# A delta-rule scan's state update as four per-head VectorE operations in place of a scaling and an add of full width

**Trace summary.** One profiled execution on the slowest core, in us unless ns is written; L12 is line 12 of the kernel. 1 busy time (PEld: TensorE's weight loads), 2 busy tenths in 40 slices (PEclk: granted clock), 3 DMA queues, 4 the chain that ended last, 5 costly groups with the idle time before them and its releaser, 6 DMA issues.

```text
span 1474.6 us, 34923 instructions; the slowest of 8 cores (1467.8 to 1474.6 us)
## 1 busy us (share of the span) xinstructions
PE 1274.2 (86%) x13032; PEld 791.4 (54%) x13116; DVE 875.6 (59%) x1534; ACT 697.4 (47%) x1350; POOL 415.6 (28%) x520
## 2 busy tenths in 40 slices
PE   3777799988799987999967759999887999889998
PEld 3444344566478876544433533446645778764443
DVE  1457599353855556535593767973556656663556
ACT  2457797545144443322234778964442544432220
POOL 1124211052545443200032440003435454421000
PEclk9899899999899999999988989999998999999999
DMA  9912566171000004476415127023400000065562
GB/s 189 196 29 45 59 81 81 29 86 17 1 17 18 17 3 74 67 120 83 52 26 86 25 31 100 1 33 44 58 1 16 3 18 17 19 100 70 74 86 115
DMA packets 83029, 80.60 MB, mean 55 GB/s; under 512 B 7856, under 2 KB 75568, under 8 KB 82864
## 3 DMA queue, kind: packets, MB, share of 16 engines
q0 software_dynamic: 62656, 58.04, 30.0%
q1 hardware_dynamic: 20208, 20.31, 4.5%
HBM read 125.62 MB, written 10.75 MB: 92 GB/s over the span
## 4 chain that ended last, share of the span: by engine, by line
PE 64%; DVE 14%; issue 8%; ACT 7%; DMA 3%; POOL 2%; DVEq 0%; SPq 0%; ACTq 0%; POOLq 0%
PE pp L892 9%; PE pp L797 5%; PE pp L495 5%; PE pp L803 5%; PE pp L883 4%; PE pp L577 3%; PE ps L614 3%; DVE arena L1286 3%; DMA x<-xin 3%; DVE arena L1294 3%; PE ps L892 3%; PE pp L659 2%; DVE scr L1477 2%; PE pp L641 2%; PE pp L928 2%
## 5 line engine op out<-in xcount | busy, mean ns | idle before, releaser
L1099 ACT ACTIVATE arena<-pp 128x1024 bf16<-128x1024 f32 x160 | 161.4, 1023 | 19.7 <-PE pp L577 13.2
L892 PE MATMUL pp<-hT,wr 128*128 128x512 bf16 x580 | 138.6, 379 | 0.6
L1286 DVE TENSOR_TENSOR arena<-pp,arena 128x512 f32<-128x512 f32 (+2 forms) x121 | 79.0, 653 | 91.0 <-ACT arena L1248 84.6
L1477 DVE RECIPROCAL scr<-ps 64x512 f32<-64x512 f32 x32 | 107.4, 3355 | 29.7 <-PE ps L614 29.2
L1248 ACT ACTIVATE arena<-pp 128x512 f32<-128x512 f32 x74 | 44.2, 597 | 150.6 <-PE pp L892 150.6
L577 PE MATMUL pp<-arena 100*128 100x512 bf16 x320 | 98.6, 391 | 9.4 <-ACT arena L1099 3.6
L1297 DVE TENSOR_REDUCE arena<-scr 128x8 f32<-128x768 f32 (+2 forms) x68 | 50.5, 743 | 81.1 <-ACT scr L1126 75.9
L614 PE MATMUL ps<-arena 128*128 128x512 bf16 x308 | 93.8, 384 | 1.6 <-issue 0.4
L892 PEld LDWEIGHTS pp<-hT,wr 128*128 128x128 bf16 x592 | 57.9, 98 | 69.4
L1829 POOL DMA_DIRECT2D wr<-w_in x32 | 28.8, 903 | 200.6 <-PE pp L883 94.6
L495 PE MATMUL pp<-hT,wr 128*128 128x512 bf16 x303 | 71.9, 392 | 6.2 <-ACT hT L985 4.5
(11 more groups left out here) (364 smaller groups left out, 3084.7 us busy)
## 6 DMA issues: line engine op xcount, KB each, us to landing
wr<-w_in POOLq DMA_DIRECT2D x28, 1024.0 KB, 12.9
wm<-w_mod POOLq DMA_DIRECT2D x16, 512.0 KB, 5.7
wr<-w_br POOLq DMA_DIRECT2D x6, 1024.0 KB, 12.6
wr<-w_mod POOLq DMA_DIRECT2D x4, 1024.0 KB, 25.5
x<-xin SPq DMA_DIRECT2D x8, 512.0 KB, 26.9
wr<-w_o POOLq DMA_DIRECT2D x4, 1024.0 KB, 14.2
y<-x SPq DMA_DIRECT2D x8, 512.0 KB, 2.6
nckv<-arena SPq DMA_DIRECT2D x16, 128.0 KB, 1.7
```

Of the source, the lines that this page charges most:

```text
L892: x = pe.matmul(out=gl[:], lhsT=wgp[:, kc, (oc_ % 4) * 128:(oc_ % 4 + 1) * 128], rhs=hT[:, kc, hf * 512:(hf + 1) * 512], start=(kc == 0), ...
L1099: act.activation(out=PT[idx % 3], in_=SP2.tile("S", l, idx)[:], func=AF.Exp, scale=SC).then_inc(*act_attn.up(("PT", l, idx)))
L1286: return dve.tensor_tensor(out=out, in0=in0, in1=in1, op=op)
L1477: dve.reciprocal(out=rden[own], in_=po[ones]).then_inc(*dve_attn.up())
```

**Old kernel.**

| | before |
|---|---|
| time, median of 3 runs | 1476.61 us (1475.06 to 1477.06) |
| the profiled execution: its time / its span | 1476.12 us / 1474.6 us |
| spans of the 8 cores | 1467.8 to 1474.6 us |
| busy: PE / PEld | 1274.2 us (86%) / 791.4 us (54%) |
| busy: DVE / ACT / POOL | 875.6 (59%) / 697.4 (47%) / 415.6 us (28%) |
| chain that ended last: PE / DVE / ACT | 64% / 14% / 7% |
| 440 to 570 us (scan, layer 0): PE / DVE / ACT busy | 119.89 / 79.72 / 61.10 us of 130.00 |
| 1160 to 1290 us (scan, layer 1): PE / DVE / ACT busy | 118.57 / 79.19 / 59.49 us of 130.00 |

**Computes.**

```python
def step(S, xs):
    qi, ki, ui, wi, gi, di = xs
    v_new = ui - wi @ S
    att = jnp.einsum('bhid,bhjd->bhij', qi, ki) * di
    o = (qi * jnp.exp(gi)[..., None]) @ S + att @ v_new
    gl = gi[..., -1:]
    S = S * jnp.exp(gl)[..., None] + jnp.einsum('bhcd,bhce->bhde', ki * jnp.exp(gl - gi)[..., None], v_new)
    return S, o
```

**Modification.** The operation that scales the state into Sa, at the beginning of a step, is left out. When DS is there, four operations, one for each head's 128 columns, multiply the old state by the head's decay (a per-partition scalar) and add DS from PSUM. From step 1 on they read and write Sc in place; Sa holds only the starting state. The waits of the two old operations stand ahead of the four.

```diff
@@ -1682,13 +1682,6 @@
             def g_scan(l, s_, d):
                 c, k = cd(s_, d), (l, s_, d)
                 yield True
-                if s_ == 0:
-                    w.wait_ge(*d_s0[d].at("s0", l, d))
-                    tt(Sa[d], Sa[d], b4(egl[:, d, c, :]), ALU.mult).then_inc(*dve_gdn.up(("Sg",) + k))
-                else:
-                    w.wait_ge(*dve_gdn.at("S", l, s_ - 1, d))
-                    e = egl[:, d, c, :] if s_ % 2 else egk[:, d, s_ // 2 - 1 if d == 0 else 3 - s_ // 2, :]
-                    tt(Sa[d], Sc[d], b4(e), ALU.mult).then_inc(*dve_gdn.up(("Sg",) + k))
                 yield True
                 w.wait_ge(*pe_gdn.at(*("KS",) + k))
                 if s_ >= 1:
@@ -1701,12 +1694,18 @@
                 yield True
                 yield True
                 w.wait_ge(*pe_gdn.at(*("DS",) + k))
-                w.wait_ge(*dve_gdn.at(*("Sg",) + k))
                 if s_ % 2 == 0 and s_ >= 2:
                     w.wait_ge(*d_st[d].at("st", l, s_ - 1, d))
                 if s_ >= 1:
                     w.wait_ge(*act_gdn.at("Sb", l, s_, d))
-                tt(Sc[d], Sa[d], v4(CB[d]), ALU.add).then_inc(*dve_gdn.up(("S",) + k))
+                if s_ == 0:
+                    w.wait_ge(*d_s0[d].at("s0", l, d))
+                else:
+                    w.wait_ge(*dve_gdn.at("S", l, s_ - 1, d))
+                e = egl[:, d, c, :] if s_ % 2 or not s_ else egk[:, d, s_ // 2 - 1 if d == 0 else 3 - s_ // 2, :]
+                for h in range(4):
+                    x = stt(Sc[d][:, h, :], (Sc if s_ else Sa)[d][:, h, :], e[:, h:h + 1], v4(CB[d])[:, h, :], ALU.mult, ALU.add)
+                x.then_inc(*dve_gdn.up(("S",) + k))
                 yield True
                 for _ in range(2 * d):
                     yield True
```

**Forecast.** In the scan, TensorE was taken as nearly always busy in fixed order, VectorE costing time only where TensorE waits. 2 x (4.9 lost - 0.8 returned) = 8.2 us, taken as 7.4, gave 1484.0 us, range 1478.0 to 1488.5.

**Effect.** About level: a run takes 0.36% more time than it did.

The changed kernel takes 1480.64 us (median of 5 runs, 1479.90 to 1484.42), the kernel before 1476.61 us (1475.06 to 1477.07 over 5 runs). The ratio is 1.0036, with a 95% interval of 1.0021 to 1.0052: slower by 4.0 us.

What follows compares the result with a forecast made beforehand.

Steps and rivals of the forecast that it cites:

- The main cause: DeltaNet scan: four operations take 1.12 us against the add's 0.68, so each direction's new state comes 0.44 us later.
- Steps 0 to 3: Of eight scan steps per layer: direction 1's output product waits for ScalarE's bank copy, no slack; each 0.44 us longer.
- Steps 4 to 6: Of eight scan steps per layer: TensorE's product waits for VectorE's output add behind both updates; each 0.88 us longer.
- Step 7: Last of the eight scan steps per layer: 0.5 us taken as lost.
- What comes back: Beginning of scan steps: removed scaling mostly hidden behind mask matmuls; where these have run out, about 0.8 us per layer returns.
- The sum: Both layers' scans: 2 x (4.9 - 0.8) = 8.2 us slower, taken as 7.4 since some late updates are absorbed.

**Why the prediction was right, and where its sum missed.**

**The main cause was named rightly.** The prediction said that four operations take longer than one, that the PSUM bank with direction 0's output is emptied behind them, and that TensorE's output product of direction 1 waits for that. The four took 1.11 us per direction where the full-width add took 0.68. TensorE, which had come just in time, stood 0.18 us in step 2 and 0.61 us in step 4 of layer 0. By step 4 a scan was 1.83 us (layer 0) and 1.57 us (layer 1) longer. With one operation of 512 columns (0.74 us) in place of the four this lengthening was gone (-0.06 and -0.40 us), and the kernel took 1470.79 us, 0.35% less than the kernel before. (That kernel gives all four heads the first head's decay, so its output is not the reference's; its work is otherwise the same.) So it is the split into four that makes the change slower. With the bank emptied ahead of the update, four operations lengthened the scan nowhere through step 4 against the kernel before in the same order, so up to there they act through that wait. In steps 4 and 5 of that order a wait came up at another place, ahead of the triangular inverse's next product (0.50 us in step 4).

**Steps 0 to 3: forecast 0.44 us each, 1.8 us per layer.** Measured, 1.2 and 1.1 us per layer. The prediction saw no slack between the end of ScalarE's copy of the bank and the product. In step 2 the copy had ended 0.21 us before the product started, and with the change only about 0.14 us lay between (488.18 to 488.32). That is 0.07 us of slack. The rest of layer 0's difference is step 0, which lost only 0.11 us.

**Steps 4 to 6: forecast 0.88 us each, as VectorE's output add stands behind both directions' updates.** Step 4 lost 0.65 and 0.45 us net, and step 5's wait for the add grew by 0.87 us (1.01 to 1.88 us). In these two steps the mechanism was as forecast. For step 6 alone no run separates it.

**Step 7: forecast 0.5 us, without a row behind it.** Nothing was lost there. The lengthening of a scan is the same at the last output product as one step earlier (2.57 and 2.57, 2.18 and 2.18 us).

**What comes back: forecast 0.8 us per layer, where the removed scaling had stood ahead of the inverse in step 6 alone.** That wait of TensorE was 0.75 us and is gone, so this part held. What the term left out is step 5, and it is the prediction's largest omission. The prediction asked only what stood behind the scaling on VectorE. It overlooked GpSimd, whose product beside the scalings took 2.06 us instead of 1.16. In step 5 that product leads to the output norm's root, for which VectorE and then TensorE stood. With the scaling gone TensorE's standstill fell from 2.67 to 1.80 us in every scan; with the scaling put back, and nothing made of its result beyond step 0, it was 2.67 us again in 15 of 16. With one operation in place of four 2.4 and 2.3 us per layer came back between step 4 and the scan's end, the clock's part included, where the prediction had 0.8.

**The clock has no term in the sum.** TensorE's clock stood at 1.2 GHz for 13.9 and 13.4 us of a scan after the change, against 10.4 and 9.7 us before, so a part of the 2.5 us is this; how much, no run separates. Where it falls does not follow from the length of the standstill alone. Behind the standstill of step 5 it fell in 13 of 16 scans before (2.67 us), in 3 of 16 with the change (1.80 us), in 8 of 16 with one operation (1.80 us too), and in 9 of 16 with the scaling put back (2.67 us in 15).

**The sum.** Per layer the prediction had 4.9 us lost and 0.8 us returned, and a rounding down to 7.4 us for both. Measured were 2.5 us in each scan. Of these 5.0 us 1.0 was made up behind the second scan, for a reason that is open, and 4.0 us stand in the time. The time is inside the range, and the size is nearly twice too large: steps 0 to 3 cost less, step 7 costs nothing, and more is returned by step 5. The direction and the path were foreseen; that the time fell into the range says little for the single terms.

**What to carry to other kernels.**

An operation that is split by head pays a fixed part each time: here four operations of 128 columns took 1.11 us where one of 512 took 0.74. And the change exchanged work that was hidden at the start of most steps for time at their end, where another engine waited. When an operation is removed or moved, look at what runs beside it on the other engines too, since a neighbour may have been slowed by it. And where two kernels differ by a few tenths of a per cent, compare them stage by stage on all cores. With the bank emptied ahead of the update the changed kernel took 2.7 us longer than its counterpart, as if the change lost time in the scan in that order too, while its scans were 0.2 and 1.4 us shorter.

**What the runs showed of the hardware.**

GpSimd's bf16 product of 512 columns took 1.16 us alone and 2.06 us when VectorE's two scalings, each with two inputs in SBUF, ran beside it. In one step of layer 0 of the kernel before:

```profile
496.60 0.68 DVE L1286 TENSOR_TENSOR scr<-scr,arena 128x512 f32<-128x512 f32 x1
496.85 2.06 POOL L1883 TENSOR_TENSOR arena<-arena,scr 128x512 bf16<-128x512 bf16 x1 [2.62 <-ACT scr L1164]
497.20 0.68 DVE L1286 TENSOR_TENSOR wr<-wr,arena 128x512 f32<-128x512 f32 x1
```

The product started at 496.85, and the two scalings filled VectorE from 496.60 to 497.80: 0.95 us of waiting and 1.16 us of work make 2.1, about what was measured. Beside VectorE's operations with one input in PSUM it kept its 1.16 us, as at 374.29 us of the changed kernel, where two operations of 512 columns and the first of four of 128 columns, all with such an input, ran beside it. The four operations of the new state never ran beside this product. The Trainium skill, in "SBUF — State Buffer", section "SBUF: two separate sides", has GpSimd and VectorE share one pair of ports, held for a whole instruction by a VectorE operation with two SBUF inputs. The trace agrees.

The fused operation took 0.341 us at 128 columns and 0.742 us at 512, so about 0.21 us of each does not depend on the columns ((0.742 - 0.341) / 384 is 1.04 ns per column). In a row of four, each after the first took 0.26 us of VectorE's time, so that about 0.12 us of each stayed as a fixed part. The Trainium skill, in "VectorE: DVE Perf Modes", section on the TRN2 errata, advises tiles of 512 elements and more for this reason; the trace agrees in kind.

A scalar given per partition cost more than a constant. In the kernel with the scaling into Sa put back beside the four operations, the same 128-column form took this with the constant 1.0 (step 0) and with the decay's column, as busy us and mean ns:

```profile
L1294 DVE SCALAR_TENSOR_TENSOR scr<-scr,arena,pp 128x128 f32<-128x128 f32 x56 | 15.6, 340 | 0.0
...
L1294 DVE SCALAR_TENSOR_TENSOR scr<-scr,pp 128x128 f32<-128x128 f32 x8 | 1.7, 278 | 0.0
```

That is 62 ns more per operation. Step 0 with the decay's column took 0.34 us too (in the changed kernel), so it is the scalar and not the step. In the row of four the operations started 0.26 us apart with the column and 0.20 us apart with the constant.
